# Weight conversions in paced pieces, first-half loads with fewer stores to wait for, and a later MLP fill

## Chip, cores and metric

The kernel runs on all 8 cores of one Trainium2 chip. Each core computes its own half of one sequence (4 sequences, two halves each); the cores exchange nothing. Core `i` gets 4096 own tokens and the 2048 tokens ahead of them as context (zeros for the first half). The metric is the device time of the slowest core in microseconds, lower is better.

## What is computed

```python
def reference(x, ...):
    a = rms_norm(h, mix_norm_g)
    proj = jnp.einsum('bsd,de->bse', a, w_in)          # u_pool | q | k | v, 512 wide each
    y_pool = multiscale_pool_mixer(u_pool, pool_w, pool_scale)   # trailing windows 2/4/8/16
    y_attn = dilated_attention_mixer(q, k, v, q_norm_g, k_norm_g, rel_bias)
    mixed = jnp.concatenate([y_pool, y_attn], axis=-1)
    h = h + jnp.einsum('bse,ed->bsd', mixed, w_out)
    c = rms_norm(h, mlp_norm_g)
    ff = jnp.square(jax.nn.relu(jnp.einsum('bsd,df->bsf', c, w_up)))
    return h + jnp.einsum('bsf,fd->bsd', ff, w_down)
```

BATCH 4, SEQ 8192, D_MODEL 1024, D_FF 4096, 8 heads of 64. The attention evaluates three patterns (window, dilation) = (128,1), (512,4), (2048,16) with a relative-position bias and combines them by their softmax denominators.

## The kernel before

A planner (`make_plan`) writes one list of steps; each engine's program is what that list holds for it, in order. Every engine so runs its own steps in plan order and waits on semaphores. SyncE (SP) issues nearly all loads and stores, GpSimd (POOL) the x loads and the weight conversions; a DMA waits for nothing by itself, it is its issuing engine that waits, and all behind it on that engine waits too.

**Projection.** The 6144 tokens of a core are 12 blocks of 512. Blocks 0 to 3 are context (k and v), blocks 4 to 11 are own: 16 groups of 8 matmuls each (`OWN_ORDER`), one bank of PSUM a group. x is loaded by GpSimd, three buffers. k and q are normalised (ScalarE squares and exponentials, a small matmul with `bones`, k scaled on GpSimd at line 1252, q on VectorE at 1122) into five buffers `zs` and stored by SyncE to `ksc` and `qsc` in DRAM, 128 KB each (line 1305, semaphores `zst0` to `zst4`); v goes to `vsc` (line 1300, `vst0`, `vst1`). The pooling mixer's window sums run on GpSimd (line 1270) and VectorE, its output goes to `mixs`.

**Weight conversions.** w_out, w_up and w_down (float32 in DRAM) are converted to bf16 copies in DRAM by 18 DMAs from GpSimd that cast on the way (`convert`, lines 1274 to 1278), each 2 MB read and 1 MB written. `CONV_AT` puts 12 of them in the own blocks: one at group 6 of an even block, two at groups 2 and 10 of an odd one. The other six stand at attention units 24 to 144 of the plan. They have no wait of their own.

**Attention.** 384 units: 16 heads' worth (8 heads, two halves of the own tokens, `c` = 1 and 2) of 24 units; two heads are a pair and share their loads, 8 pairs. A unit is four score matmuls (line 839), an exponential on ScalarE (988), a multiplication by the bias table on VectorE (1171) and the matmuls with v (868, 877, 880). `pair_loads` lists a pair's ten loads: keys (`KL`, 1 MB), queries for each head (`QL`), values in six parts (`VL1`, `VL2`), each with the unit from which its buffer is free. Pair 0's loads and pair 1's keys are free at 0 and are all issued at block 8, group 5. `emit_load` gives each load the store counts to wait for: all stores planned so far, `P.total`.

**MLP.** Eight blocks of 512 tokens: 8 tiles of w_out, the norm, 32 tiles of w_up, 32 of w_down; a tile is 8 matmuls, its weights come 12 tiles ahead (`LW`, line 1394). The first part of these tiles fills the attention from unit 204 on (`spread(items[:cut], 204, 386)`, `alone`); before unit 204 attention runs alone. The mix for MLP block 0 is loaded at unit 197 (`joined`).

## Time and profile before

| | us |
|---|---|
| median of 3 runs | 1730.71 (1721.97 to 1959.81) |
| profiled execution, its own time | 1722.68 |
| its span, slowest core (core 0) | 1721.1 |
| spans of the eight cores | 1705.2 to 1721.1 |
| TensorE busy | 1544.1 (90%) |
| VectorE, ScalarE, GpSimd busy | 810.6, 697.8, 147.4 |

The span runs from the first to the last instruction of a core. All cores do the same work; core 0 is the one read here. "DMA share" is the mean busy share of the core's 16 DMA engines, "PEclk" the granted clock of TensorE as a part of full speed. A chain entry "DMA ksc<-arena" is a store of keys from on-chip memory (`arena`) to DRAM, "arena<-qsc" a load of queries. In the list of what a DMA took, the time is from issue to landing. A row of stretches gives, for each engine, its busy time and the number of its instructions (x).

### The profile page before, as it was taken

The numbers are of one execution on the slowest core, as the hardware profiler recorded it, in microseconds if no ns is written. First come the engines' busy times: TensorE is split into PE (matmuls) and PEld (weight loads), VectorE is DVE, ScalarE is ACT, GpSimd is POOL, SyncE is SP. The second block draws the span as 40 slices with busy tenths as digits, with TensorE's granted clock in tenths as the row PEclk, the third lists the DMA queues.
The fourth block names the chain that finished last, engine by engine and source line by source line (L and its number), as shares of the span: only waits on it lengthen the run. The fifth ranks groups of instructions, "written<-read, shape, count | busy, mean of one in ns | idle before, by whom it ended". The sixth has DMA issues, their size and how long they took to land.

```text
span 1721.1 us, 31685 instructions; the slowest of 8 cores (1705.2 to 1721.1 us)
## 1 busy us (share of the span) xinstructions
PE 1544.1 (90%) x10101; PEld 804.9 (47%) x10256; DVE 810.6 (47%) x1329; ACT 697.8 (41%) x1197; POOL 147.4 (9%) x146
## 2 busy tenths in 40 slices
PE   3996999597376759999999999999999999999999
PEld 1443444244376635455555555554444444444444
DVE  2466775476377744544544554452332332333330
ACT  3655875466378724423532442341131131221220
POOL 1323442243000000000000000000000000000000
PEclk8999999898689879999999999999999999999999
DMA  9799889957967735756675765556765765756553
GB/s 181 173 185 171 128 145 192 197 116 124 118 185 219 211 93 187 216 180 201 198 221 155 240 198 155 181 178 181 214 195 169 231 181 172 227 177 184 171 159 117
DMA packets 167838, 306.57 MB, mean 178 GB/s; under 512 B 36608, under 2 KB 74624, under 8 KB 164800
## 3 DMA queue, kind: packets, MB, share of 16 engines
q1 hardware_dynamic: 161104, 272.61, 53.3%
q0 software_dynamic: 5280, 31.61, 14.3%
q8 instruction: 91, 1.49, 0.4%
q14 instruction: 67, 0.55, 0.1%
q10 hardware_dynamic: 1296, 0.31, 0.1%
HBM read 290.93 MB, written 64.01 MB: 206 GB/s over the span
## 4 chain that ended last, share of the span: by engine, by line
PE 79%; DMA 10%; SPq 3%; issue 3%; DVE 3%; ACT 2%; POOL 0%; DVEq 0%; ACTq 0%; POOLq 0%
PE ps L911 25%; PE ps L902 24%; PE ps L801 12%; PE ps L889 7%; PE ps L839 4%; DMA ksc<-arena 4%; DMA qsc<-arena 2%; PE ps L868 1%; PE ps L877 1%; DMA arena<-xT 1%; DMA arena<-vsc 1%; PE ps L774 1%; PE ps L880 1%; DMA mixs<-arena 1%; SPq L1356 1%
## 5 line engine op out<-in xcount | busy, mean ns | idle before, releaser
L911 PE MATMUL ps<-arena 128*128 128x512 bf16 x1996 | 452.3, 379 | 2.7
L902 PE MATMUL ps<-arena 128*128 128x512 bf16 x1990 | 446.4, 380 | 3.2 <-issue 0.2
L911 PEld LDWEIGHTS ps<-arena 128*128 128x128 bf16 x2048 | 199.0, 98 | 233.2 <-issue 0.6
L902 PEld LDWEIGHTS ps<-arena 128*128 128x128 bf16 x2048 | 199.0, 98 | 232.3 <-issue 2.4
L1022 ACT ACTIVATE arena<-ps 128x512 f32<-128x512 f32 x256 | 153.0, 597 | 348.6 <-PE ps L902 329.1
L1211 DVE TENSOR_TENSOR arena<-arena 128x512 bf16<-128x512 f32 x256 | 177.0, 693 | 247.9 <-ACT arena L1022 247.9
L801 PE MATMUL ps<-arena 128*128 128x512 bf16 (+1 forms) x1254 | 289.6, 380 | 4.4 <-DVE arena L1058 3.1
L988 ACT ACTIVATE arena<-ps 128x512 bf16<-128x512 f32 x384 | 203.4, 605 | 131.9 <-PE ps L839 101.2
L1171 DVE TENSOR_TENSOR arena<-arena 128x512 bf16<-128x512 bf16 x384 | 160.4, 429 | 156.3 <-ACT arena L988 89.2
L801 PEld LDWEIGHTS ps<-arena 128*128 128x128 bf16 x1280 | 124.8, 99 | 154.2 <-issue 13.4
L839 PE MATMUL ps<-arena 128*128 128x128 bf16 x1536 | 133.7, 233 | 34.4 <-DMA arena<-qsc 22.2
L1010 ACT ACTIVATE arena<-arena 128x512 f32<-128x512 f32 x64 | 40.3, 630 | 245.4 <-DVE arena L1195 206.4
L889 PE MATMUL ps<-arena 128*128 128x512 bf16 x498 | 122.0, 387 | 17.3 <-DMA arena<-mixs 14.1
L839 PEld LDWEIGHTS ps<-arena 128*128 128x128 bf16 x1536 | 106.7, 124 | 37.5 <-issue 36.5
L1195 DVE TENSOR_TENSOR arena<-ps,arena 128x512 f32<-128x512 f32 x64 | 44.2, 691 | 159.8 <-PE ps L889 159.7
L1216 DVE TENSOR_TENSOR arena<-ps,arena 128x512 f32<-128x512 f32 x64 | 44.1, 690 | 140.2 <-PE ps L911 140.2
L889 PEld LDWEIGHTS ps<-arena 128*128 128x128 bf16 x512 | 50.0, 99 | 77.3 <-issue 23.1
L1110 DVE TENSOR_TENSOR arena<-ps,arena 128x512 f32<-128x512 f32 x80 | 66.8, 838 | 27.1 <-PE ps L801 26.0
L877 PE MATMUL ps<-arena 128*128 128x64 bf16 x1024 | 47.7, 201 | 33.1 <-DMA arena<-vsc 16.0
L1252 POOL TENSOR_TENSOR arena<-arena 128x512 bf16<-128x512 f32 x48 | 65.8, 1379 | 133.5 <-ACT arena L961 102.9
L959 ACT ACTIVATE arena<-ps,small 128x512 f32<-128x512 f32 x80 | 54.5, 682 | 48.2 <-PE ps L807 26.1
L953 ACT ACTIVATE arena<-arena 128x512 bf16<-128x512 f32 x80 | 49.7, 622 | 55.4 <-DVE arena L1110 55.3
(71 smaller groups left out, 966.0 us busy)
## 6 DMA issues: line engine op xcount, KB each, us to landing
arena<-wup_bf SPq DMA_DIRECT2D x256, 256.0 KB, 3.2
arena<-wdn_bf SPq DMA_DIRECT2D x256, 256.0 KB, 2.9
arena<-xT SPq DMA_DIRECT2D x8, 2048.0 KB, 8.9
arena<-wo_bf SPq DMA_DIRECT2D x64, 256.0 KB, 3.3
out<-arena SPq DMA_DIRECT2D x64, 256.0 KB, 2.2
arena<-vsc SPq DMA_DIRECT2D x72, 192.0 KB, 5.2
arena<-vsc SPq DMA_DIRECT2D x16, 768.0 KB, 6.7
arena<-xT POOLq DMA_DIRECT2D x22, 512.0 KB, 12.3
```

Of the source, the lines that this page charges most:

```text
L801: t = e.matmul(o, lhsT=lhsT, rhs=rhs, start=kt == 0, stop=kt == 7)
L839: t = e.matmul(o, lhsT=lhsT, rhs=rhs, start=True, stop=True)
L877: t = e.matmul(o, lhsT=lhsT, rhs=x[:, :, par, :], start=first, stop=False, skip_group_check=True)
L889: t = e.matmul(bank(k["bank"]), lhsT=wring[k["wt"] % NW][:, j, :], rhs=mixb[:, j, :], start=j == 0, stop=j == 7)
L902: t = e.matmul(bank(k["bank"]), lhsT=wring[k["wt"] % NW][:, j, :], rhs=cT[:, j, :], start=j == 0, stop=j == 7)
L911: t = e.matmul(bank(k["bank"]), lhsT=wring[k["wt"] % NW][:, j, :], rhs=ffT[:, 8 * q + j, :], start=q + j == 0, stop=q == 3 and j == 7)
L988: e.activation(out=PTr[i % 4], in_=bank(b), func=AF.Exp).then_inc(S["mb%d" % b], 1)
L1022: e.activation(out=rl[k["u"] % 2], in_=bank(k["bank"]), func=AF.Relu).then_inc(S["mb%d" % k["bank"]], 1)
L1110: e.tensor_tensor(out=o, in0=x, in1=y, op=ALU.mult).then_inc(S["mb%d" % bk], 1)
L1171: e.tensor_tensor(out=PT[i % 4].rearrange("p (a b) -> p a b", a=2), in0=PTr[i % 4].rearrange("p (a b) -> p a b", a=2), in1=bass.AP(tab.ten ...
L1211: e.tensor_tensor(out=ffT[:, k["f"], :], in0=r, in1=r, op=ALU.mult).then_inc(S["ff"], 1)
L1252: e.tensor_tensor(out=zs[z % 5].rearrange("p (a r) -> p r a", r=4), in0=r4(raw[z % 4]), in1=r4(rsqk[z % 2]), op=ALU.mult).then_inc(S["z_mu ...
```

## The change

- A conversion is cut into eight pieces of 16 rows (256 KB read, 128 KB written), 144 in all: twelve in each own block, after groups 1, 2, 3, 5, 6, 7, 9, 10, 11, 13, 14 and 15, and 48 in attention, one every four units from 8 to 196. Each waits for TensorE's count of projection groups or score units at its place in the plan.
- Store counts are noted at block 8, group 5 (for the first half, c = 1) and at unit 30 (for the second, c = 2), and loads wait for these. For c = 1 these are the stores planned up to block 8, group 5.
- The ten loads that are free at 0 are issued one by one, after every third group from block 8, group 5 to block 10, group 2. The list of loads is sorted by the unit from which they are free.
- The MLP's fill starts at unit 212 instead of 204 and still ends at 386; attention runs alone up to 212.

```diff
-CONV_AT = {b: (2, 10) if b % 2 else (6,) for b in range(4, NBLK)}
+CONV_AT = {b: (1, 2, 3, 5, 6, 7, 9, 10, 11, 13, 14, 15) for b in range(4, NBLK)}
...
 def convert(P):
-    i = P.count("conv")
+    n = P.count("conv")
+    i, part = n // 8, n % 8
     P.bump("conv_o" if i < 2 else "conv_u" if i < 10 else "conv_d%d" % (i - 10), 16)
-    P.add("CONV", i=i)
+    P.add("CONV", i=i, part=part, mm=P.total["mm"], sc=P.total.get("sc", 0))
...
     if kind == "KL":
         P.bump("kl%d" % k["slot"], 16)
-        k["stores"] = {n: P.total[n] for n in ("zst0", "zst1", "zst2", "zst3", "zst4")}
+        k["stores"] = {n: P.stored[k["c"]][n] for n in ("zst0", "zst1", "zst2", "zst3", "zst4")}
...
+            if i == 30:
+                P.stored[2] = dict(P.total)
...
     loads = [ld for c in (1, 2) for j in range(4) for ld in pair_loads(P, c, j)]
+    loads.sort(key=lambda x: x[0])
...
             if b == 8 and i == 5:
                 assert not tab
-                for ld in [x for x in loads if x[0] == 0]:
-                    loads.remove(ld)
-                    emit_load(P, ld[1], ld[2])
+                P.stored[1] = dict(P.total)
+            if P.stored and i % 3 == 2 and loads[0][0] == 0:
+                ld = loads.pop(0)
+                emit_load(P, ld[1], ld[2])
...
-    fill += spread(items[:cut], 204, 386)
-    attention(P, pend, loads, fill, (24, 48, 72, 96, 120, 144), 204)
+    fill += spread(items[:cut], 212, 386)
+    attention(P, pend, loads, fill, tuple(range(8, 200, 4)), 212)
...
             elif kind == "CONV":
-                i = k["i"]
+                ew.wait_ge(S["mm"], k["mm"])
+                if k["sc"]:
+                    ew.wait_ge(S["sc"], k["sc"])
+                i, rows = k["i"], slice(16 * k["part"], 16 * k["part"] + 16)
                 if i < 2:
-                    e.dma_start(out=wo_bf[i], in_=w_out[i]).then_inc(S["conv_o"], 16)
+                    e.dma_start(out=wo_bf[i, rows], in_=w_out[i, rows]).then_inc(S["conv_o"], 16)
```

The conversions of w_up and w_down and the query and value loads are changed in the same way, and the waits for whole conversions count eight times as much.

On SyncE at block 8 (stores have `arena` on the right, loads on the left), before:

```order
L1305 DMA qsc<-arena 128x512 [waits z_mul_q]
L1326 DMA arena<-ksc 128x4096 [waits t_exp,zst0,zst1,zst2,zst3,zst4]
L1335 DMA arena<-qsc 64x2048 [waits q_zero]
L1355 DMA arena<-vsc 128x192 [waits vst0,vst1]
L1356 DMA arena<-vsc 128x768
L1355 DMA arena<-vsc 128x4x192
L1356 DMA arena<-vsc 128x768
L1355 DMA arena<-vsc 128x4x192
L1356 DMA arena<-vsc 128x768
L1345 DMA arena<-vsc 128x3072 x2
```

and at the same place in the changed kernel:

```order
L1315 DMA qsc<-arena 128x512 [waits z_mul_q]
L1336 DMA arena<-ksc 128x4096 [waits t_exp,zst0,zst1,zst2,zst3,zst4]
L1315 DMA qsc<-arena 128x512 [waits z_mul_q]
L1345 DMA arena<-qsc 64x2048 [waits q_zero]
L1319 DMA mixs<-arena 128x512 [waits mb1]
L1315 DMA qsc<-arena 128x512 [waits z_mul_q]
L1319 DMA mixs<-arena 128x512 [waits mb3]
L1315 DMA qsc<-arena 128x512 [waits z_mul_q]
L1365 DMA arena<-vsc 128x192 [waits vst0,vst1]
L1366 DMA arena<-vsc 128x768
```

The loads stood in one run between two stores; now stores stand between them.

On SyncE where the second pair's loads begin (the last stores of block 11, then the query load), before:

```order
L1305 DMA ksc<-arena 128x512 [waits mm,x_on,z_mul_k]
L1305 DMA ksc<-arena 128x512 [waits z_mul_k]
L1335 DMA arena<-qsc 64x2048 [waits zst0,zst1,zst2,zst3,zst4,sc]
L1355 DMA arena<-vsc 128x192 [waits vst0,vst1,pv]
L1356 DMA arena<-vsc 128x768
```

and in the changed kernel:

```order
L1315 DMA ksc<-arena 128x512 [waits mm,x_on,z_mul_k]
L1315 DMA ksc<-arena 128x512 [waits z_mul_k]
L1345 DMA arena<-qsc 64x2048 [waits sc]
L1365 DMA arena<-vsc 128x192 [waits pv]
L1366 DMA arena<-vsc 128x768
```

The places are the same; the waits for the stores are gone from the query and value loads.

On GpSimd from one own block to the end of its window sums (L1270 window sums, L1252 scaling of k), before:

```order
L1252 TENSOR_TENSOR arena<-arena 128x4x128 [waits k_rs,zst1]
L1276 DMA wup_bf<-w_up 32x16384
L1270 TENSOR_TENSOR arena<-arena 128x2x131 [waits w_a,w_b,u_pool]
L1270 TENSOR_TENSOR arena<-arena 128x2x131 [waits w_b]
L1270 TENSOR_TENSOR arena<-arena 128x2x2x131 [waits w_a,w_b,u_pool]
L1270 TENSOR_TENSOR arena<-arena 128x2x2x131 [waits w_b]
L1270 TENSOR_TENSOR arena<-arena 128x8x130 [waits w_b]
L1270 TENSOR_TENSOR arena<-arena 128x4x128 [waits w_b]
```

and in the changed kernel:

```order
L1259 TENSOR_TENSOR arena<-arena 128x4x128 [waits k_rs,zst1]
L1286 DMA wup_bf<-w_up 16x4096 [waits mm] x4
L1277 TENSOR_TENSOR arena<-arena 128x2x131 [waits w_a,w_b,u_pool]
L1277 TENSOR_TENSOR arena<-arena 128x2x131 [waits w_b]
L1286 DMA wup_bf<-w_up 16x4096 [waits mm] x2
L1277 TENSOR_TENSOR arena<-arena 128x2x2x131 [waits w_a,w_b,u_pool]
L1286 DMA wup_bf<-w_up 16x4096 [waits mm]
L1277 TENSOR_TENSOR arena<-arena 128x2x2x131 [waits w_b]
L1286 DMA wup_bf<-w_up 16x4096 [waits mm]
L1277 TENSOR_TENSOR arena<-arena 128x8x130 [waits w_b]
```

One conversion of 32 chunks without a wait became pieces of 16 chunks, each with a wait for TensorE's groups, and they stand between the window sums. In attention GpSimd holds nothing but conversions, in both.

## Rows read from the trace of the kernel before

**Rows 1.** Busy time by stretch: length, engines busy (instructions), PEclk, DMA share, GB/s.

```profile
108.00:405.00 297.00, 259.52 (x1167) 116.47 (x1187) 192.69 (x265) 184.98 (x297) 109.09 (x101) 0.95 0.82 153
405.00:613.00 208.00, 122.32 (x2169) 113.83 (x2170) 123.84 (x254) 135.12 (x262) 6.91 (x9) 0.81 0.77 177
613.00:1721.00 1108.00, 1082.83 (x6420) 538.58 (x6542) 452.06 (x730) 323.12 (x562) 0.00 (x0) 0.99 0.61 184
```

**Rows 2.** The same view by own block, 4 to 8 (PE PEld DVE ACT POOL).

```profile
125.00:161.00 36.00, 32.48 (x147) 14.45 (x149) 27.74 (x40) 28.39 (x54) 14.34 (x13) 1.00 1.01 162
161.00:206.00 45.00, 34.49 (x148) 15.22 (x150) 26.34 (x34) 30.29 (x51) 14.59 (x14) 0.89 0.83 142
206.00:238.00 32.00, 31.84 (x146) 14.49 (x148) 22.34 (x32) 22.52 (x35) 14.36 (x13) 1.00 0.79 144
238.00:270.00 32.00, 31.84 (x147) 14.46 (x148) 23.44 (x32) 22.49 (x35) 14.34 (x14) 1.00 1.10 161
270.00:326.00 56.00, 34.09 (x141) 14.74 (x143) 21.39 (x32) 21.97 (x34) 13.72 (x13) 0.82 0.85 201
```

**Rows 3.** TensorE's instructions in order of time, block 8's stall.

```profile
321.18 0.58 PE L807 MATMUL ps<-arena,bones 128*128 128x512 bf16 x1 [19.46 <-ACT arena L953]
```

**Rows 4.** The same view by stretch of attention running alone.

```profile
405.00:452.00 47.00, 29.04 (x488) 27.27 (x487) 24.67 (x53) 32.04 (x63) 6.91 (x9) 0.80 0.95 128
452.00:474.00 22.00, 0.13 (x2) 0.00 (x0) 2.74 (x4) 1.00 (x2) 0.00 (x0) 0.50 0.88 108
474.00:522.00 48.00, 34.68 (x604) 32.19 (x605) 35.89 (x72) 38.26 (x74) 0.00 (x0) 0.89 0.63 183
522.00:564.00 42.00, 27.86 (x517) 26.27 (x516) 29.21 (x60) 31.03 (x60) 0.00 (x0) 0.87 0.77 228
564.00:598.00 34.00, 28.18 (x541) 25.90 (x539) 29.33 (x62) 31.14 (x62) 0.00 (x0) 0.95 0.69 204
```

**Rows 5.** The score matmuls of line 839 alone by stretch (PE, PEld).

```profile
474.00:522.00 48.00, 21.32 (x232) 16.86 (x232) 0.89 0.63 183
522.00:564.00 42.00, 17.29 (x192) 13.79 (x192) 0.87 0.77 228
564.00:598.00 34.00, 17.05 (x200) 13.43 (x200) 0.95 0.69 204
```

**Rows 6.** Chain that ended last, in order of time: start, us, what.

```profile
140.20 29.71 DMA ksc<-arena
...
263.05 17.84 DMA qsc<-arena
...
292.15 11.00 SPq L1356
...
413.60 34.20 DMA ksc<-arena
...
596.85 9.82 DMA mixs<-arena
606.80 5.55 DMA arena<-mixs
```

**Rows 7.** Transfers that touch ksc, then those that touch wdn_bf (six conversions' slowest).

```profile
DMA to landing us min/median/max: 1.7/8.6/34.2
DMA to landing us min/median/max: 2.5/3.0/60.7
```

**Rows 8.** GpSimd's instructions in order of time, 408 to 420 us.

```profile
413.36 2.99 POOL L1278 DMA_DIRECT2D wdn_bf<-w_down  x6
```

**Rows 9.** What SyncE waited for, 250 to 620 us: total, times, longest.

```profile
SPq L715 <- DMA ksc<-arena: 50.9, 4, 33.7
```

**Rows 10.** What TensorE waited for, 405 to 660 us: total, times, longest.

```profile
PE ps L839 <- DMA arena<-qsc: 22.2, 1, 22.2
PE ps L877 <- DMA arena<-vsc: 16.0, 4, 7.1
PE ps L889 <- DMA arena<-mixs: 12.6, 1, 12.6
```

More of the change, by code:

```diff
@@ L75, in __init__ @@
         self.ev_end = {}
+        self.stored = {}
         self.open = set()
@@ L359, in emit_load @@
         P.bump("kl%d" % k["slot"], 16)
-        k["stores"] = {n: P.total[n] for n in ("zst0", "zst1", "zst2", "zst3", "zst4")}
+        k["stores"] = {n: P.stored[k["c"]][n] for n in ("zst0", "zst1", "zst2", "zst3", "zst4")}
     elif kind == "QL":
         P.bump("ql%d" % k["hh"], 16)
-        k["stores"] = {n: P.total[n] for n in ("zst0", "zst1", "zst2", "zst3", "zst4")}
+        k["stores"] = {n: P.stored[k["c"]][n] for n in ("zst0", "zst1", "zst2", "zst3", "zst4")}
     elif kind == "VL2":
         P.bump("vl2", 32)
-        k["stores"] = {n: P.total[n] for n in ("vst0", "vst1")}
+        k["stores"] = {n: P.stored[k["c"]][n] for n in ("vst0", "vst1")}
     else:
         P.bump("vl1_%d" % (k["g"] + 1), 32)
-        k["stores"] = {n: P.total[n] for n in ("vst0", "vst1")}
+        k["stores"] = {n: P.stored[k["c"]][n] for n in ("vst0", "vst1")}
     P.add(kind, **k)
@@ L562, in joined @@
         load_mix(P, 0)
+    assert loads[0][0] > 0
     P.banks = [b for b in P.banks if b < 2]
```

10 lines of the change are left out of this document (5 added, 5 removed).

## Prediction

> **What bounds the kernel now.** I read the busy time by stage first. From 613 us to the end TensorE is busy 1082.83 of 1108 us at a granted clock of 0.99 [rows 1]: the MLP with what is left of attention mixed in is bound by TensorE, and the change moves nothing there but its start. Ahead of it lie the eight own projection blocks (108 to 405 us) and the first 204 attention units (405 to 613 us), with TensorE busy 259.5 of 297 and only 122.3 of 208 us. So the change can win what these two stages lose, and no more.
>
> Cut by block [rows 2]: a block with nothing wrong takes 32.0 us (206 to 238, TensorE busy 31.84). Block 4 takes 36, block 5 45 and block 8, where the first pair's loads are issued, 56: 4 + 13 + 24 = 41 us over. In the long block TensorE stands 19.46 us before one small matmul [rows 3]. Cut by attention stretch [rows 4], with the score matmuls counted [rows 5] (four a unit): 564 to 598 us did 200 / 4 = 50 units in 34 us, 0.68 us a unit; 522 to 564 did 48 in 42 us, 0.875. Between 452 and 474 TensorE does nothing. All 204 units take 194 us (405 to 599); at 0.68 they would take 139.
>
> What ends those waits is in the chain in order of time [rows 6]. It is not compute: it is small stores of 128 KB that land late (29.71, 17.84, 34.20 us; the quickest of this kind takes 1.7 us [rows 7]) and SyncE stuck 11.00 us in issuing one load, in the middle of its burst. The third store is the clearest. GpSimd issues six whole conversions one behind another at 413.36 us [rows 8], since nothing in its program holds it back. The key store issued at 413.60 lands at 447.8. SyncE waits for that landing (33.7 us [rows 9]) before it issues the second pair's query load, because that load is told to wait for all stores, those of blocks 8 to 11 too. TensorE then waits 22.2 us for this load [rows 10].
>
> **Why a store takes 34 us.** Meanwhile the 16 engines are busy at a share of 0.95 and 0.88 at 128 and 108 GB/s [rows 4]: they work on conversions, not on the store. The store's 128 rows are 8 chunks an engine; a conversion is 32 chunks (the order prints 32x16384), 2 an engine; the six are 12 an engine and last 60.7 us [rows 7], 5 us a chunk. 34.2 / 8 = 4.3: it looks as if an engine alternates between the two queues and each small chunk of the store stands behind one large chunk of a conversion. A piece in the change is 16x4096: one chunk an engine, a quarter as long, some 1.3 us (estimate, 60.7 / 6 / 8). With one piece in flight a store is then held back 1 to 3 us, not 34.
>
> The Trainium skill, "DMA: Bandwidth & Descriptors", section on queues, rings and completion order, says that an engine takes turns between its queues but drains a whole packet of some 9 to 17 descriptors at a turn. By that rule the store's 8 chunks would have gone in one turn, behind 10 us at most (two chunks), and the 34.20 us row speaks against it; were it so, the pieces would save little on a store, and of the sum the burst and the query load would be left, 17 + 22 us, 1684 us.
>
> **The change part by part.**
>
> *Whole conversions to pieces, held to TensorE's pace.* The same bytes: 18 conversions, 144 pieces. In the own blocks 12 conversions' worth before and after (96 pieces), 12 pieces a block now where there were one or two conversions; block 4, already behind, gets half a conversion more. GpSimd issues 12 pieces a block at 0.5 us (2.99 / 6 [rows 8]), 6 us beside 14.3 of 32 us busy [rows 2]: hidden, unless its waits are late (a rival). The piece's wait is for a matmul group that stands ahead, in TensorE's order, of what GpSimd does next (key scaling, window sums), so behind it nothing waits longer. Blocks 4 and 5 lose 17 us; the table loads that also crowd them stay, so I give back half, 8 us.
>
> *First pair's ten loads spread* over blocks 8 to 10, one in three groups (6 us). Before they held SyncE from 280.9 (the store's landing, 263.05 + 17.84) to 303.2 (292.15 + 11.00), 22 us in which no store was issued. Spread, with stores in between, the store that was kept waiting is issued on time. The load bytes stay and fall on blocks whose share is 1.10 (238 to 270, which still kept TensorE at 31.84 of 32). I take 17 of the 24 us. Own blocks: 8 + 17 = **25 us** won; the bounds are 8 (only the burst's tail goes) and 41 (all).
>
> *Loads of the first half wait for blocks 0 to 7 alone; six conversions turned into 48 pieces, one in four units.* The 33.7 us wait of SyncE has no cause left in the order: the query load waits for its score count alone. Behind it on SyncE stand the vsc loads and y stores of the pair, so they come early too. What could be late next is the tight value loads, which may be issued only 8 to 20 units before use: TensorE waited 16.0 us for them over four places [rows 10]. All work of the DMA engines stays: 0.82 x 297 + 0.77 x 208 = 404 us of 505 [rows 1]. With the stalls out it must fit in less, and the pieces take 1.3 us of every 3. So I do not take 0.68 us a unit but 0.77, halfway to the 0.85 that 474 to 564 us ran at ((48 + 42) / (58 + 48) units): 204 x 0.77 = 157 where 194 was. **37 us** won; bounds 21 (0.85) and 55 (0.68).
>
> *MLP fill from unit 212.* Eight more units run alone, 8 x 0.77 = 6.2 us, and their matmuls, 28.18 / 50 = 0.56 us a unit [rows 4, 5], leave the TensorE-bound part: 6.2 - 4.5 = **1.7 us** lost. But the MLP's first matmul now waits for the mix store and load (9.82 + 5.55 us [rows 6]) issued at the same unit as before, 12.6 us of TensorE's wait [rows 10]; eight units of work lie in front of it, so 6.2 of it is covered: **6.2 us** won. The denser fill behind changes nothing while TensorE is the bound. With that cover gone it is 1.7 lost.
>
> **Sum.** 25 + 37 + 6.2 - 1.7 = 66.5 us off this execution, which took 1722.7 us beside its span of 1721.1 (the runs: median 1730.7, lowest 1722.0): 1656.2 us. TensorE's granted clock is 1.00 (2.4 GHz) in full blocks and 0.50 (1.2 GHz) in the stretch where it stands [rows 2, 4]; what that costs is in the block and stretch times already. DMA check: 404 / (505 - 66.5) is a share of 0.92; more than any long stretch holds now, less than the 1.10 of one full block.
>
> **Rivals.**
> 1. *Attention stays at 0.85 us a unit* because pieces lengthen the value loads. For: the 16.0 us row, and the engines are worked for 0.69 x 34 = 23 to 0.77 x 42 = 32 us in a stretch of 50 or 48 units [rows 4] before a conversion is added. Against: a small chunk waits for at most one piece. 1722.7 - 25 - 21 - 4 = 1673 us. Chance 0.18.
> 2. *The DMA engines are the bound*: stalls go, waits of the same kind return in small change through blocks 8 to 11 and all pairs. For: 404 of 505. Against: share 1.10 with TensorE full. Both weak bounds: 1722.7 - 8 - 21 = 1694. Chance 0.14. This is also the form in which the change does not do what it says.
> 3. *Slower: each piece has a fixed price on the engines.* If a piece costs the 1.7 us of the quickest small store on top, 126 more transfers x 1.7 = 214 us; 404 + 214 = 618 us of DMA work in 505: at least 113 longer, 1836 us. It decides from (505 - 404) / 126 = 0.8 us a piece. Against: the six conversions at 413 us are in flight at once, so such a price overlaps. Chance 0.03. The Trainium skill's same page (anatomy of one DMA, SWDGE path) has about 2 us fixed plus bytes over 436 GB/s, and its bandwidth section wants transfers of 1 MiB and up: if none of it overlapped, an estimate by it is 126 x 2 = 252 us more work, which no row here shows.
> 4. *Slower: GpSimd late.* If a piece ahead of each of four window sums delays it by one group (32 / 16 = 2 us) and VectorE waits for it in order, 4 x 2 x 8 = 64 us, with the 48 us of 96 issues: 1722.7 - 66.5 + 112 = 1768. It decides once the sum ends behind the group in which VectorE uses it. Against: GpSimd is idle 18 of 32 us. Chance 0.03.
>
> **Numbers.** Forecast 0.62, range of its own 1636 to 1685. The whole range reaches to rivals 1 and 2: 1636 to 1694. At the fast end it leaves out the sum in which both stages lose less than a third of what they do now (41 and 55 us won in full would give 1622). Outside lie rivals 3 and 4 and the ends, less than 0.2. A measurement here tells about 2% from no change; 2% under the median is 1696. Faster 0.62 + 0.18 + 0.01 of rival 2: 0.81; same 0.13, the rest of it; slower 0.06.
>
> **What would show it.** Right: no store of 128 KB over some 12 us; SyncE without a wait for ksc stores in attention; block 8 to 9 at 32 to 40 us; no TensorE wait for arena<-qsc; the first score matmul near 380, the first MLP matmul near 551 us (613 - 25 - 37 + 6.2 - 6.2), 1108 - 4.5 us behind it. Wrong: TensorE waits for arena<-vsc above 30 us in all (rival 1); share near 1 with several blocks at 36 and more (2); SyncE or TensorE waiting for GpSimd's L1270 (4). An MLP part longer than 1110 us would break the sum from the other end.

## The result, and the profile after

| | before | after |
|---|---|---|
| median of 7 runs, us | 1724.92 | 1710.55 |
| ratio | | 0.9911 (95%: 0.9885 to 0.9937) |
| profiled execution, its own time | 1722.68 | 1709.42 |
| its slowest core's span | 1721.1 (core 0) | 1707.9 (core 4) |

The ratio compares undisturbed executions only; in two of the 7 before and one of the 7 after, some cores ran at a lower granted clock, and these took up to 1959.81 us. The change wins 0.9%, within 2% of no change. The forecast was 1656 us, its range 1636 to 1694: the result lies outside, some 54 us above the forecast. Of the 66.5 us that were forecast to come off the profiled execution, 13.3 came. The direction was right, the size was not.

Four stage times carry the rest of this text. Each is read in all eight cores of one profiled execution, and the median stands here: where the **own** blocks end (start of the first score matmul), the part in which attention runs **alone** (to the first MLP matmul with w_out), the **mixed** part (to the last score matmul), and the **tail**.

| us | own ends | alone | mixed | tail | span |
|---|---|---|---|---|---|
| before | 400.8 | 206.0 | 520.3 | 587.3 | 1713.9 |
| after | 390.2 | 185.1 | 536.4 | 588.0 | 1698.6 |
| difference | -10.6 | -20.9 | +16.1 | +0.7 | -15.3 |
| predicted | -25 | -37 (net of the fill) | -4.5 | 0 | -66.5 |

Busy time by stretch of the changed kernel (core 4), cut as [rows 1] and [rows 2] are: length, busy time and instructions of PE, PEld, DVE, ACT and POOL, granted clock, DMA share, GB/s.

```profile
108.00:393.00 285.00, 258.79 (x1148) 115.39 (x1169) 199.73 (x263) 183.07 (x296) 149.18 (x185) 0.96 0.89 161
393.00:583.00 190.00, 127.59 (x2267) 117.98 (x2270) 128.82 (x265) 140.10 (x273) 27.50 (x52) 0.86 0.82 191
583.00:1707.00 1124.00, 1085.15 (x6324) 536.44 (x6446) 447.78 (x720) 318.06 (x552) 0.00 (x0) 0.98 0.60 181
123.00:158.00 35.00, 30.77 (x130) 13.16 (x131) 24.17 (x34) 23.53 (x45) 16.90 (x20) 0.95 1.02 152
158.00:210.00 52.00, 43.16 (x186) 19.25 (x191) 35.53 (x47) 38.41 (x65) 23.47 (x30) 0.90 0.83 156
...
302.00:348.00 46.00, 34.54 (x151) 15.22 (x152) 26.24 (x35) 23.11 (x36) 18.42 (x22) 0.89 1.01 213
```

The third line is the one that turned the wrong way: MLP and mixed attention take 1124 us where they took 1108, with about the same work of TensorE (1085.15 against 1082.83). GpSimd's load is as forecast (149.18 against 109.09 us) and hid.

The chain that ended last, in order of time, now holds these long pieces, for [rows 6]:

```profile
134.74 29.10 DMA qsc<-arena
...
286.17 25.79 DMA ksc<-arena
...
431.88 9.81 DMA arena<-vsc
471.61 8.50 DMA arena<-vsc
518.69 10.68 DMA arena<-vsc
568.62 8.01 DMA mixs<-arena
576.75 5.50 DMA arena<-mixs
```

Small stores still take 25 to 29 us to land in the own blocks. There are two such pieces where there were four before (three stores and SyncE's 11.00 us); the 34.20 us store ahead of attention is gone, and value loads stand in its stead. What SyncE does while the first of these stores is under way (its instructions in order of time, in the stall of blocks 4 and 5):

```profile
134.74 0.32 SPq L1315 DMA_DIRECT2D qsc<-arena  x1
135.11 0.70 SPq L1328 DMA_DIRECT2D arena<-fd  x1
136.07 0.53 SPq L1310 DMA_DIRECT2D vsc<-arena  x1
139.28 4.88 SPq L1315 DMA_DIRECT2D ksc<-arena  x1
144.26 5.75 SPq L1319 DMA_DIRECT2D mixs<-arena  x1
150.10 4.73 SPq L1315 DMA_DIRECT2D ksc<-arena  x1
...
288.12 13.37 SPq L1366 DMA_DIRECT2D arena<-vsc  x1
```

`arena<-fd` is a load of the bias tables. Issuing a store takes 0.32 us as a rule and 4.7 to 5.8 us here: SyncE itself is held. The last line is one value load of the spread ones at block 8; it holds SyncE for 13.37 us, longer than the 11.00 us of [rows 6] in the burst.

### The profile page after: what moved, and what is told of

It reads as the page before. It is cut to its first block, busy times and chain, and to the rows that moved or that the text cites. A ratio compares the mean times of both kernels' runs of the same rounds, so it can differ in the third digit from the quotient of the medians.

```text
span 1707.9 us, 31951 instructions; the slowest of 8 cores (1685.1 to 1707.9 us)
## 1 busy us (share of the span) xinstructions
PE 1551.0 (91%) x10101; PEld 805.8 (47%) x10256; DVE 819.4 (48%) x1329; ACT 696.6 (41%) x1197; POOL 208.0 (12%) x272
## 3 DMA queue, kind: packets, MB, share of 16 engines
q1 hardware_dynamic: 161104, 272.61, 54.4%
## 4 chain that ended last, share of the span: by engine, by line
PE 81%; DMA 8%; DVE 3%; issue 3%; ACT 2%; SPq 1%; POOL 0%; DVEq 0%; ACTq 0%; POOLq 0%
PE ps L918 25%; PE ps L909 25%; PE ps L808 12%; PE ps L896 7%; PE ps L846 5%; PE ps L875 2%; DMA qsc<-arena 2%; DMA arena<-vsc 2%; PE ps L884 2%; DMA ksc<-arena 2%; DMA arena<-xT 1%; DMA mixs<-arena 1%; PE ps L887 1%; PE ps L781 1%; DMA arena<-mixs 1%
## 5 line engine op out<-in xcount | busy, mean ns | idle before, releaser
L1178 DVE TENSOR_TENSOR arena<-arena 128x512 bf16<-128x512 bf16 x384 | 161.0, 430 | 127.7 <-ACT arena L995 84.3
L884 PE MATMUL ps<-arena 128*128 128x64 bf16 x1024 | 47.6, 201 | 37.9 <-DMA arena<-vsc 29.4
L1117 DVE TENSOR_TENSOR arena<-ps,arena 128x512 f32<-128x512 f32 x80 | 66.6, 836 | 25.9 <-PE ps L808 25.8
L966 ACT ACTIVATE arena<-ps,small 128x512 f32<-128x512 f32 x80 | 54.4, 681 | 27.6 <-PE ps L814 27.5
```

The lines of the kernel that those rows point to most:

```text
L884: t = e.matmul(o, lhsT=lhsT, rhs=x[:, :, par, :], start=first, stop=False, skip_group_check=True)
L1117: e.tensor_tensor(out=o, in0=x, in1=y, op=ALU.mult).then_inc(S["mb%d" % bk], 1)
L1178: e.tensor_tensor(out=PT[i % 4].rearrange("p (a b) -> p a b", a=2), in0=PTr[i % 4].rearrange("p (a b) -> p a b", a=2), in1=bass.AP(tab.ten ...
```

## The experiments

Sixteen kernels. "Block 5 to 6" is the distance between the norm matmuls of these two blocks, median over the cores; 32.0 us is an undisturbed block. Where no ratio stands, the time is that of the profiled execution (after: 1709.42).

| us | own ends | alone | mixed | 5 to 6 | 9 to 10 | 10 to 11 | time or ratio to before |
|---|---|---|---|---|---|---|---|
| before | 400.8 | 206.0 | 520.3 | 47.7 | 53.6 | 31.9 | |
| after | 390.2 | 185.1 | 536.4 | 48.1 | 36.6 | 33.0 | 0.9911 |
| e1 fill from 204 | 386.1 | 183.7 | 520.7 | 49.1 | 32.5 | 35.3 | 0.9786 (0.9744 to 0.9827) |
| e2 burst of loads | 400.6 | 186.0 | 532.1 | 48.0 | 55.1 | 32.0 | 0.9970 (0.9949 to 0.9991) |
| e3 all stores waited for | 388.7 | 186.9 | 533.3 | 49.0 | 42.1 | 32.0 | 0.9911 (0.9880 to 0.9942) |
| e4 whole conversions, paced | 381.2 | 198.2 | 534.0 | 43.0 | 31.9 | 38.4 | 0.9967 (0.9940 to 0.9995) |
| e5 exact mix waits | 385.6 | 178.6 | 525.8 | 48.4 | 35.0 | 33.2 | 0.9816 (0.9763 to 0.9869) |
| e6 combination | 378.7 | 177.6 | 517.8 | 42.6 | 31.9 | 38.8 | 0.9738 (0.9690 to 0.9787) |
| e7 no pieces in attention | 390.4 | 161.0 | 534.4 | 49.4 | 37.7 | 33.0 | 1684.54 |
| e8 tables spread | 377.9 | 180.9 | 533.0 | 32.8 | 32.4 | 34.2 | 1698.45 |
| e9 before, waits lifted | 398.2 | 204.7 | 520.8 | 46.6 | 53.0 | 31.9 | 1718.57 |
| e10 before, small chunks | 393.4 | 202.2 | 519.9 | 45.5 | 51.6 | 31.9 | 1722.37 |
| e11 e6 and tables spread | 381.6 | 185.1 | 521.9 | 32.5 | 31.9 | 44.0 | 0.9891 (0.9845 to 0.9937) |
| e12 e11, half the pieces late | 379.1 | 170.8 | 520.8 | 32.5 | 31.9 | 39.6 | 0.9735 (0.9646 to 0.9824) |
| e13 e6, half the pieces late | 385.6 | 167.6 | 518.7 | 46.8 | 31.9 | 39.1 | 0.9768 (0.9725 to 0.9811) |
| e14 quiet blocks 4 and 5 | 387.0 | 185.3 | 534.2 | 36.3 | 46.8 | 32.9 | 1704.86 |
| e15 uneven pieces | 383.9 | 182.9 | 533.4 | 45.5 | 32.0 | 39.8 | 1702.57 |
| e16 halves | 390.9 | 188.7 | 533.0 | 50.4 | 42.0 | 32.3 | 1710.97 |

How far one execution repeats: the own blocks are the same in after, e1, e5 and e7 (385.6 to 390.4), and in e6 and e13 (378.7 and 385.6). So 5 to 7 us there is no difference yet. The part alone has the same program in after, e2, e8, e14 and e15 (180.9 to 186.0), and in e6 and e11 (177.6 and 185.1): up to 7.5 us there is no difference either. Each stage time is from one profiled execution, so a difference has to be larger than these spreads.

### The mixed part: e1 and e5

```diff
-    fill += spread(items[:cut], 212, 386)
-    attention(P, pend, loads, fill, tuple(range(8, 200, 4)), 212)
+    fill += spread(items[:cut], 204, 386)
+    attention(P, pend, loads, fill, tuple(range(8, 200, 4)), 204)
```

> The changed kernel with the MLP's fill back at unit 204. Stages by the median over the eight cores, in us: own blocks end 390, attention alone 185, mixed part (first MLP matmul to last score matmul) 536, of the changed kernel; 401, 206, 520 before. Theory (the later fill costs the mixed part: a block's mix load now stands right behind a pair's fresh y stores, and TensorE waits for arena<-mixs 13 us there instead of 1.5): alone 179 to 182 (eight units fewer, less cover for the first mix load), mixed 518 to 524, own end 390, the time 10 to 14 us under the changed kernel. Rival (the mixed part is longer for another reason, such as the sorted list of loads, or what the pieces leave behind in the DMA queues): mixed stays at 530 or more, the time within 5 us of the changed kernel.

The later fill alone costs 15.7 us of mixed part (536.4 to 520.7), and in alone it hardly takes anything: with 8 fewer units that part is 1.4 us shorter, since the wait for the first mix, 5.4 us in after (median of the cores), is 9.2 here. Undone, it makes the change win 2.1% instead of 0.9%.

TensorE's instructions behind waits for the mix and for the norm (L1045), in order of time, changed kernel; the wait is in brackets:

```profile
582.88 7.55 PE L896 MATMUL ps<-arena 128*128 128x512 bf16 x23 [4.41 <-DMA arena<-mixs]
691.50 3.57 PE L896 MATMUL ps<-arena 128*128 128x512 bf16 x8 [7.66 <-DMA arena<-mixs]
848.58 2.72 PE L896 MATMUL ps<-arena 128*128 128x512 bf16 x6 [5.67 <-DMA arena<-mixs]
913.02 0.59 PE L902 MATMUL ps<-arena,onesm 128*128 128x512 bf16 x1 [3.17 <-DVE arena L1045]
```

and of the first experiment:

```profile
576.02 7.97 PE L896 MATMUL ps<-arena 128*128 128x512 bf16 x24 [10.69 <-DMA arena<-mixs]
681.19 3.57 PE L896 MATMUL ps<-arena 128*128 128x512 bf16 x8 [2.90 <-DMA arena<-mixs]
```

and of the kernel before (its first is in [rows 10]):

```profile
715.05 1.89 PE L889 MATMUL ps<-arena 128*128 128x512 bf16 x8 [0.42 <-DMA arena<-mixs]
...
1019.43 1.89 PE L889 MATMUL ps<-arena 128*128 128x512 bf16 x8 [1.13 <-DMA arena<-mixs]
```

Behind the first, the changed kernel waits 7.66 + 5.67 = 13.3 us for mixes and the kernel before 0.42 + 1.13 = 1.5. A matmul behind the 7.66 us wait also takes 3.57 / 8 = 0.45 us instead of 1.89 / 8 = 0.24: TensorE, which had stood, ran at the lower of its clocks (the granted clock was 0.50 from 691 to 695 us). SyncE's instructions ahead of the second wait show what is late, in the changed kernel:

```profile
678.48 0.32 SPq L1372 DMA_DIRECT2D mixs<-arena  x1
685.41 0.37 SPq L1384 DMA_DIRECT2D arena<-mixs  x1
```

and in the kernel before, where two loads of weights stand between the two (left out):

```profile
704.92 0.32 SPq L1362 DMA_DIRECT2D mixs<-arena  x1
...
709.33 0.37 SPq L1374 DMA_DIRECT2D arena<-mixs  x1
```

In the changed kernel a y store of attention goes out at 678.48 (it lands at 685.28), and the mix load behind it waits until 685.41, because a mix load waits for all y stores planned so far, also for one that it doesn't read. The kernel before waits for such a store as well, but there is more time: SyncE gets to this load 8.1 us ahead of the moment at which TensorE could use the mix, in the kernel before and in the first experiment, and 5.0 us ahead with the fill from 212, where the y store stands right in front of it (medians of the cores; for the load after it 9.9 and 6.1 us). The load itself takes 5.8 to 8.0 us. The fifth kernel makes the load of block B wait for the y stores of block B alone:

```diff
+                        if j == 3:
+                            P.mixed[4 * (c - 1) + g] = {n: P.total[n] for n in ("yst0", "yst1") if n in P.total}
...
-    P.add("LM", B=B, stores={n: P.total[n] for n in ("ust0", "ust1", "ust2", "ust3", "yst0", "yst1")},
+    P.add("LM", B=B, stores={**{n: P.total[n] for n in ("ust0", "ust1", "ust2", "ust3")}, **P.mixed[B]},
```

> The changed kernel (fill from unit 212) with one wait made exact: the load of the mix for an MLP block waits for the y stores of its own tokens alone, not for all y stores planned so far. Stages of the changed kernel by the median over the cores: own blocks end 390, alone 185, mixed part 536 us. Theory (the later fill cost the mixed part through TensorE's wait for arena<-mixs and what follows from it): mixed 518 to 524 in spite of unit 212, alone 180 to 183 (the first mix load does not wait for a fresh store either). Rival (the denser fill and the shifted places cost by themselves, the mix waits are only part of it): mixed 527 to 533.

With the fill still at 212 mixed is 525.8, between what the two expected: 10.6 of the 15.7 us are back. Alone is 6.5 us shorter, of which the first mix wait gives 3 (5.4 to 2.3); the rest is within what executions differ by. The waits for mixes behind the first are 5.13 + 2.37 us in the core read, those for the norm stay at 6.2. As medians of the cores the waits for these mixes are 13.0 us in after, 6.6 here, 2.6 in e1 and 2.9 before: most of the other 5 us are still the load, which SyncE still reaches only 5.0 us ahead of its use.

### The own blocks: e2, e8, e14, e15

```diff
-            if P.stored and i % 3 == 2 and loads[0][0] == 0:
-                ld = loads.pop(0)
-                emit_load(P, ld[1], ld[2])
+                while loads[0][0] == 0:
+                    ld = loads.pop(0)
+                    emit_load(P, ld[1], ld[2])
```

> The changed kernel with the first pair's ten loads issued at once at block 8, group 5, as before. Theory (the spread moves the stall from block 8 to block 9 and only makes it smaller: 24 us became 14): own blocks end at 398 to 402 instead of 390, attention alone stays at 185, the mixed part at 536. Rival (with conversions in pieces a burst does no harm beyond what the spread loads do): own end 388 to 392. Second rival (the spread carries all that the own blocks won): own end 402 or more.

In the burst the own blocks end at 400.6, as before. So the spread of the ten loads (the first pair's nine and the second pair's keys) makes the whole gain of this stage, 10.4 us, and the pieces none; 53.6 us of block 9 to 10 became 36.6.

The six table loads, one every second group of block 4, are spread to one every fourth (four in block 4, two in block 5); the exponentials that prepare the tables, which follow them one by one, so come later too:

```diff
-            if tab and i % 2 == 1:
+            if tab and i % 4 == 1 or len(tab) <= 12 and i % 2 == 1 and tab:
```

> The changed kernel with the six bias table loads (0.5 MB each) spread over twice as many groups of blocks 4 and 5. From the x norm of block 5 to that of block 6 TensorE's groups take 48 us before and after, where 32 is a clean block. Theory (the store that lands 29 us late there stands behind the table loads in SyncE's own queue, so pieces could not help it): 34 to 42 us. Rival (conversions and x loads crowd it, the tables are beside the point): 46 to 50 us.

The distance 48.1 falls to 32.8, the next is 37.7, and the blocks end 12.3 us earlier. SyncE at the same place of this kernel:

```profile
137.97 0.32 SPq L1315 DMA_DIRECT2D ksc<-arena  x1
138.34 0.42 SPq L1328 DMA_DIRECT2D arena<-fd  x1
139.31 0.32 SPq L1319 DMA_DIRECT2D mixs<-arena  x1
142.16 0.32 SPq L1315 DMA_DIRECT2D ksc<-arena  x1
142.57 0.38 SPq L1319 DMA_DIRECT2D mixs<-arena  x1
```

None of these stores holds SyncE, although the DMA share is 0.99 here (137 to 150 us, core 7) and 1.00 in the stall of the changed kernel (139 to 155 us). The other traffic there is the conversions'. Two kernels move only these (`CONV_AT` of the fourteenth, then of the fifteenth):

```diff
-CONV_AT = {b: (1, 2, 3, 5, 6, 7, 9, 10, 11, 13, 14, 15) for b in range(4, NBLK)}
+CONV_AT = {b: tuple(range(16)) for b in range(6, NBLK)}
...
+CONV_AT = {b: tuple(range(16)) if b % 2 else (1, 3, 5, 7, 9, 11, 13, 15) for b in range(4, NBLK)}
```

> The changed kernel with no conversion pieces in blocks 4 and 5, and 16 pieces a block in blocks 6 to 11 in their place; tables, loads and fill as changed. Theory: the stall behind block 5 comes from the table loads, which stand in SyncE's own queue ahead of the store; then the distance from block 5 to block 6 stays at 40 to 46 us (48.1 in the changed kernel, 32.0 in an undisturbed block) with no conversion beside it. Rival: the conversions' traffic causes it, and the distance falls to 32 to 37 us. The denser pieces of the later blocks may cost there: distances of the blocks behind 9 and 10 (36.6 and 33.0 in the changed kernel) by up to 10 us more.

> The changed kernel with its 96 pieces of the own blocks laid out as the kernel before has its whole conversions: 8 pieces in an even block, 16 in an odd one, so block 4 carries two thirds of what it does in the changed kernel. The distance from block 5 to block 6 was 48.1 us with 12 pieces in each of blocks 4 and 5, 43.0 with one and two whole conversions there (the fourth kernel), 36.3 with none. Theory: only the amount of conversion beside the table loads counts, not its cut; then the distance is 41 to 45 us and the own blocks end at 379 to 386 us. Rival: small pieces cost the engines more than whole conversions of the same bytes; then the distance stays at 46 us or more and the end at 387 us or more.

With no conversion beside the tables the distance is 36.3, with tables spread 32.8 (and 37.7 for the next): either cure works, so the stall is both together, and the theory that put it on the tables alone fell with the fourteenth kernel. But the 96 pieces have to go somewhere: at 16 a block beside the loads, 9 to 10 grew from 36.6 to 46.8, and the end came only 3.2 us earlier, which is no difference. The fifteenth, 8 pieces in block 4 and 16 in block 5, has 45.5, half a microsecond outside the 41 to 45 of the theory that only amounts count, and ends at 383.9, inside its 379 to 386. The whole conversions of e4 (43.0 and 381.2) are thus no better than pieces in the same amounts; 2.7 us between them is within what executions differ by.

### Attention alone: e3, e4, e7, e9, e10, e16

```diff
-        k["stores"] = {n: P.stored[k["c"]][n] for n in ("zst0", "zst1", "zst2", "zst3", "zst4")}
+        k["stores"] = {n: P.total[n] for n in ("zst0", "zst1", "zst2", "zst3", "zst4")}
```

(and so for the other loads); the ninth kernel is the reverse, the kernel before with the changed kernel's store counts.

> The changed kernel with loads waiting for all stores planned so far, as before. Theory (conversions in pieces let the last key stores land within 12 us, so the lifted wait is worth only that): attention alone 185 + 3 to 8 = 188 to 193 us, own end 390. Rival (the lifted wait is what removed the 22 us wait for the second pair's queries): alone 200 to 207.

> The kernel before with one edit: loads wait for the stores of their own half alone. Whole conversions, six at once at the end of the projection, as before. Stages before, median of the cores, in us: own end 401, alone 206, mixed 520. Theory (each chunk of a transfer from SyncE's queue stands behind a large chunk of a conversion while the six are in flight, the pair's loads as well as the last key store; lifting the wait frees the queue but not the engines): alone 196 to 206. Rival (the lifted wait alone removes the 22 us in which TensorE waited for queries): alone 182 to 188.

The waits are worth 1.8 us of alone in the one and 1.3 in the other, no more than chance, and the ratio of e3 is that of the change. Of the two edits that the forecast priced together at 37 us, the lifted waits bought almost nothing. The waits of the other cores of the kernel before say why; core 4, 385 to 620 us, SyncE and then TensorE:

```profile
SPq L715 <- DMA ksc<-arena: 1.5, 1, 1.5
```

```profile
PE ps L877 <- DMA arena<-vsc: 35.9, 5, 20.5
PE ps L889 <- DMA arena<-mixs: 10.0, 1, 10.0
PE ps L839 <- DMA arena<-qsc: 7.3, 1, 7.3
```

SyncE's wait for the last store of keys is 33.7 and 27.8 us in cores 0 and 1, and 1.3 to 2.4 us in the other six, although the part alone took 199.3 to 208.3 us in all eight. In core 0 TensorE waits 22.2 for queries and 16.0 for values [rows 10], 38.2 in all; in core 4 it is 7.3 + 35.9 = 43.2; the median over the cores is 39.2. The 61 us of queued conversions take their toll from whichever transfer comes next: the store in two cores, the value loads in six. Lifting the wait moved it, no more (39.9 us in e9, median).

```diff
-CONV_AT = {b: (1, 2, 3, 5, 6, 7, 9, 10, 11, 13, 14, 15) for b in range(4, NBLK)}
+CONV_AT = {b: (2, 10) if b % 2 else (6,) for b in range(4, NBLK)}
...
-    attention(P, pend, loads, fill, tuple(range(8, 200, 4)), 212)
+    attention(P, pend, loads, fill, (24, 48, 72, 96, 120, 144), 212)
```

(whole conversions, each still behind TensorE's count at its place)

> The changed kernel with whole conversions again, at the places of before, but each held to TensorE's pace by the same kind of wait. Theory (a store's chunks take turns with the conversion's chunks, so chunk size sets how late a store lands): stores of 128 KB land up to 10 to 18 us late, own end 394 to 400, alone 188 to 198. Rival (pacing alone matters, the size of a piece does not): own end 388 to 392, alone 182 to 187, the time within 4 us of the changed kernel. Third possibility (small pieces cost more than they give): both stages shorter than in the changed kernel.

Alone 198.2 against 185.1, TensorE's waits for queries and values in all 33.6 us (median) against 25.9: here the cut, with the 48 places that come with it in place of six, is worth 13.1 us, and 11.3 against the highest of the kernels with eighths (186.9). All else (the pacing, the lifted waits, and the fill's eight units with their cover) is worth 206.0 - 198.2 = 7.8, little more than executions differ by. In the own blocks the theory missed: they end at 381.2 and not at 394 to 400, which e15 puts on the amounts beside the tables.

The seventh kernel leaves out the 48 pieces of attention; tiles of w_down then read the two converted ones in turn.

```diff
-    attention(P, pend, loads, fill, tuple(range(8, 200, 4)), 212)
+    attention(P, pend, loads, fill, (), 212)
...
-                    ew.wait_ge(S["conv_d%d" % m], 128)
+                    ew.wait_ge(S["conv_d%d" % (m % 2)], 128)
```

> The changed kernel with the 48 attention pieces left out (w_down tiles 2 to 7 are read from the converted copies of tiles 0 and 1, so the output is not the reference's). It prices the pieces in attention. Theory (the pieces share the DMA engines with value loads, weights and x, and that is why attention alone took 0.87 us a unit and not 0.77): alone 160 to 168 us instead of 185. Rival (the value loads are late by themselves, as they wait for buffers and for each other; the pieces cost next to nothing): alone 180 or more.

Alone falls from 185.1 to 161.0: the pieces cost 24 us, 0.5 us each, wherever they hide. What TensorE waits for, 385 to 620 us, in the changed kernel (core 4):

```profile
PE ps L884 <- DMA arena<-vsc: 29.4, 4, 10.7
```

and in the seventh (core 5, the highest of its cores):

```profile
PE ps L884 <- DMA arena<-vsc: 15.6, 4, 7.3
```

The medians are 25.9 and 10.0. Two kernels then ask whether the size of a chunk does it. The tenth is the kernel before with every whole conversion told as 16 x 8 x 4096, 128 chunks of a quarter of the size, bytes and places unchanged:

```diff
-                    e.dma_start(out=wdn_bf[i - 10], in_=w_down[i - 10])...
+                    e.dma_start(out=wdn_bf[i - 10].rearrange("(a b) c -> b a c", b=16), in_=w_down[i - 10].rearrange("(a b) c -> b a c", b=16))...
```

> The kernel before with one edit: each conversion stays one DMA of the same bytes at the same place without a wait, but its access pattern is written so that it goes in 128 chunks of 4096 elements (8 an engine) and not in 32 of 16384 (2 an engine). Theory (turns are taken chunk by chunk, so chunk size sets how late a 128 KB store lands): the store that took 34 us behind the six conversions lands in 8 to 14 us, alone falls from 206 to 184 to 195 us. Rival (the backlog of bytes ahead counts, not the chunk): that store still takes 28 us or more, alone 203 to 208. The own blocks stay at 401 give or take 4 by both.

Its slowest core waits 1.7 us for the store of keys, but six cores waited 1.3 to 2.4 before, so this says nothing of chunks. TensorE's waits for values are 36.2 to 42.8 us in all cores, the longest 24.3 to 29.2, as large as ever; alone is 202.2, 0.8 us below what the rival expected. Its own blocks end at 393.4, outside the 401 give or take 4 of both. Small chunks in a burst cure nothing that one execution could show.

The sixteenth is the changed kernel with halves (64 rows, one chunk of 16384 elements an engine, as large as those of whole conversions) in place of eighths, at three places of a block and one in 16 units:

```diff
-    i, part = n // 8, n % 8
+    i, part = n // 2, n % 2
```

> The changed kernel with conversions cut in halves of 64 rows instead of eighths: 36 transfers of one chunk of 16384 elements an engine, three in each own block and twelve in attention, one every 16 units; all else as changed. If the size of a chunk is what delays small stores and value loads, the 16 KB-element chunk costs what it did in whole conversions: attention alone goes from 185.1 us towards the 198.2 of the fourth kernel (195 or more), and the slowest store of keys is 10 us or more. Rival: what whole conversions cost in attention was their two chunks an engine together with two conversions in flight; then halves cost about what pieces do, 183 to 190 us alone. For the own blocks: end at 381 to 387 us if fewer transfers help, 387 to 392 if only the bytes count.

Alone is 188.7 and own 390.9, within what executions differ by of the eighths' 185.1 and 390.2, and alone is not the 195 or more of a chunk's size. (The expectation's other sign, a key store of 10 us or more, tells nothing: the slowest is 32.0 us here and 31.7 in after.) So it was not the chunk's size. What the runs order alone by is how much conversion is queued at once: 12 MB of reads in a burst 206.0, 2 MB at a time 198.2, 1 MB 188.7, 256 KB 185.1, nothing 161.0 us. A cut in two brings most of what the cut in eight does. The rival's two conversions in flight are not there: in e4 each of the six has landed (7.5 to 17.3 us) before the next is issued, in all eight cores. How much goes at once and where in the stage it goes (units 24 to 144 in e4, 8 to 184 in e16) changed together, and no run holds one of the two fixed.

Where in attention the conversions cost is seen from the start of a unit's first score matmul to that of another (four score matmuls a unit, median of the cores):

| us | units 0 to 72 | 72 to 204 | all 204 |
|---|---|---|---|
| before | 91.8 | 102.0 | 194.2 |
| e9 before, waits lifted | 90.1 | 100.9 | 193.4 |
| e4 whole conversions, paced | 59.8 | 126.3 | 185.5 |
| e16 halves | 56.6 | 119.4 | 176.9 |
| after | 54.4 | 119.0 | 172.1 |
| e7 no pieces in attention | 50.9 | 98.2 | 149.3 |

The burst of the kernel before is over by unit 72, and what follows runs nearly as if there were no conversions. Pacing moves them: units 0 to 72 become 37.4 us shorter, and the 132 units behind take 17.0 us longer. Only the difference is won.

### Together: e6, e11, e12, e13

e6 is the changed kernel with the fill from 204, the exact mix waits, whole paced conversions in the own blocks at the places of before, and the 48 pieces in attention.

> A combination: whole paced conversions in the own blocks (as in the run with whole conversions), pieces in attention, fill from unit 204, exact mix waits, spread loads. If the stages add up: own end 381, alone 180, mixed 520, rest 588: about 1670 to 1675 us, 2.5 to 3% under the kernel before. Rival (what whole conversions win in the own blocks is a matter of where that run's waits happened to fall, and is paid back in attention): own end 388 or more, or alone 186 or more, 1680 to 1690 us.

The stages add up, and it beats both kernels, 2.6% under before: mixed 517.8, own 378.7, alone 177.6.

```diff
-            if tab and i % 2 == 1:
+            if tab and i % 4 == 1 or len(tab) <= 12 and i % 2 == 1 and tab:
```

(on e6)

> The combination run (whole paced conversions in the own blocks, pieces in attention, fill from 204, exact mix waits, spread loads) with the table loads spread over twice as many groups as well. It had own end 379, alone 178, mixed 518 us, 1676 us in all. If the table loads are what is left of block 5's stall (43 us there): own end 366 to 372, about 1667 us. Rival (the work moves into later blocks): own end 375 or more, within 3 us of the combination.

A miss. Block 5 to 6 is healed (32.5), but the distance behind it is 38.2 where it was 32.1, 10 to 11 is 44.0 where it was 38.8, and cores 2 and 3 end their own blocks at 403.0 and 398.3; 0.9891. So what the tables gave in blocks 4 and 5 was taken back later. Alone and mixed, whose edits are those of e6, are 7.5 and 4.1 us longer too, and no run tells why.

```diff
-    attention(P, pend, loads, fill, tuple(range(8, 200, 4)), 204)
+    attention(P, pend, loads, fill, tuple(range(8, 200, 8)) + tuple(range(202, 250, 2)), 204)
```

(on e11, and then on e6)

> The same with half of the 48 attention pieces at every second unit from 202 to 248, in the mixed part, and the other half one in eight units ahead of it. The pieces cost 24 us in attention running alone (185 against 161 us without them). Theory (that price is DMA time that the alone part lacks and the mixed part has to spare): alone 164 to 170, mixed 518 to 522, some 10 us under the run without this edit. Rival (in the mixed part they hold up weight tiles or the mix loads instead): mixed 526 or more, no gain.

> Adds the part that worked in the twelfth kernel to the combination of the sixth: fill of 204, whole conversions ahead of the attention stage, exact waits of the mix loads, and half of the attention stage's pieces issued in the first part of the mixed stage; the tables stay where the kernel before has them. If the parts add up: own blocks end at 379 us (378.7 in the sixth kernel), attention alone 163 to 171 (170.8 with the late pieces in the twelfth kernel), mixed part 518 to 521, rest 588, and the time is about 1660 us. Rival: what the pieces no longer cost in attention alone they cost in the mixed part, or the 7 us seen there were only variation between executions; then alone plus mixed stays at the sixth kernel's 695 us and the time at 1672 us or more.

Half of the pieces in the mixed part, where TensorE is the bound, make alone 14.3 us shorter on e11 and 10.0 on e6, and mixed at most 0.9 longer: this part adds up in both. In the time it doesn't show on e6: 0.9768 against 0.9738, intervals overlapping, the profiled execution 1680.31 us, which is on the rival's side of 1672, though not for the rival's reason: alone and mixed are 686.3 us together, and not 695. The slowest core sets the time, and in e13's profile the own blocks of the eight cores, the same program as e6's, end between 372.6 and 398.3. The median core's span is 1659.1 us, the slowest core's 1678.1. What TensorE still waits for in that slowest core, 385 to 620 us:

```profile
PE ps L887 <- DMA arena<-vsc: 15.5, 3, 9.3
PE ps L899 <- DMA arena<-mixs: 9.6, 1, 9.6
```

Its value loads are no longer what makes it last; its own blocks, ending at 398.3, are.

## Why the prediction was wrong, step by step

Three terms of the sum failed: the mixed part by 20.6 us, the rate of attention alone by 16.1, the own blocks by 14.4.

**The MLP part, 4.5 us less by the forecast, took 16.1 more.** The step took it that "the denser fill behind changes nothing while TensorE is the bound". It is the bound only while its inputs are there, and SyncE's place for a mix load, relative to the y store ahead of it and to the load's use, moved with the fill (e1, e5). The other half of that step held nearly: the cover of eight units shortened the wait for the first mix from 10.7 to 5.4 us (medians; the 12.6 of [rows 10] is the longest of the eight cores), and with the fill from 204 it was back at 9.2. The prediction's own mark ("an MLP part longer than 1110 us would break the sum") is what the profile showed: 1124.

**"So I do not take 0.68 us a unit but 0.77": it was 0.84 (172.1 / 204), and of 37 us 22.1 came.** (The 20.9 of the stage table has the eight more units and the shorter mix wait in it.) The step took 0.68, read from one stretch of 50 units, for the rate without any disturbance. With no piece at all in attention the 204 units run at 0.73 (149.3 / 204, e7), so more than half of its allowance of 0.09 was gone before the first piece; the pieces cost 172.1 - 149.3 = 22.8 us, 0.11 a unit. The stall itself went as forecast: units 0 to 72 won 37.4 us. But the pieces then ran where there had been none before, and units 72 to 204 lost 17.0. Rival 1 with its 0.85 a unit is what happened, and for its reason: waits for values of 29.4 us in the core read (median 25.9) against the mark of 30.

**"The 33.7 us wait of SyncE has no cause left" failed as a cause.** The wait was gone as forecast, and TensorE's for queries too, but e3 and e9 put under 2 us on the lifted waits, and it existed in two cores of eight; [rows 9] and [rows 10] are of one of these. The gain of this stage comes from the conversions, paced and cut. That pacing does its part already with whole ones is seen in units 0 to 72 (59.8 us in e4, 91.8 before).

**"A small chunk waits for at most one piece" (1.3 us): the argument on chunks has no run for it.** e16 has chunks four times as large at the same price, e10 chunks four times smaller without a gain. The alternation between queues, 34.2 / 8 = 4.3 us, was read from one store; the same store, issued into the same six conversions, landed in 28.3 us in core 1 and in 1.8 to 2.9 us in the other six. The Trainium skill ("DMA: Bandwidth & Descriptors", queues, rings and completion order) has whole packets of some 9 to 17 descriptors drained at a turn. By that rule the store stands behind two large chunks at most: six cores are within that, the 34.20 and 28.3 us are more, and no run here tells why two cores differ.

**Own blocks, 25 us, got 10.6; both terms were too large.** The spread loads: 17 forecast, 10.4 measured (e2). One of them still held SyncE 13.37 us, and the stall moved to 302 to 348 us, share 1.01. The 8 us of blocks 4 and 5: nothing (48.1 against 47.7). The prediction saw the table loads and gave back half; e4 and e15 show that the block is as slow with pieces as with wholes of the same amounts, e8 and e14 that thinning out either kind of traffic heals it.

**Rival 2 (the DMA engines are the bound) is what the own blocks showed in part**: in two kernels the cure of one stall came with a longer one behind it (e14, which moved the pieces there: 36.3 and 46.8 for 48.1 and 36.6; e11: 32.5 and 44.0). In e8 it didn't: its own blocks end 12.3 us earlier. A high share is no bound by itself, as a full block kept TensorE at 31.84 of 32 us at a share of 1.10 [rows 2]; the stalls came where loads or tables met conversions.

**Rivals 3 and 4 can be put aside.** 126 more transfers cost no 214 us; with 108 fewer (e16) nothing got faster (1710.97 us). The Trainium skill ("DMA: Bandwidth & Descriptors", anatomy of one DMA) has about 2 us fixed for each; were they to add up on the path, 108 fewer would save 216 us (an estimate from that figure), and e16 does not agree. GpSimd held nobody back: SyncE's waits for the key scaling were 24 with 47.5 us in all and the longest 6.5 before (100 to 400 us), and are 26 with 55.9 and 3.8; TensorE never waits for it, and in the core read nothing waits for L1277, the window sums.

## What to carry to other kernels

Before a long wait of one core becomes a term of a sum, look for it in the other cores: where only some have it and all take the same time, it is a symptom, and the cause is the queue behind it. A rate read from the best stretch of a stage is not the rate of the stage. Price background transfers by leaving them out once, not by their chunks, and ask what they will meet at the place to which pacing moves them; queue them in small lots, and put them where the compute engine is the bound. A load should wait for the stores that it reads, not for all so far, or any shift of the order can turn into a wait.

## What was not expected of the hardware

- Issuing a 128 KB store held SyncE for 4.7 to 5.8 us instead of 0.32, several in a row, and one value load for 13.37 us, while the engines' share was about 1. All behind it on SyncE is then late. With the table loads spread it was 0.32 again, at a share of 0.99: the share does not tell when SyncE is held, and no run here tells what does.
- One store, issued 0.2 us after the first of six queued conversions, took 34.2 and 28.3 us in two cores and 1.8 to 2.9 us in the other six, with the same program; the sum of TensorE's waits (36.9 to 43.2 us) hardly differs.
- Chunks of 16384 elements in place of 4096 (halves for eighths) made no difference that could be seen; 2 MB in place of 1 MB at a time did (198.2 and 188.7 us).
